# Taking out trains of zero products at four places of a two-block transformer kernel

## The chip, the core and the metric

The kernel runs as one program on one core of a Trainium2 chip. The core has a matrix engine (TensorE, PE in the rows), a vector engine (VectorE, DVE), a scalar engine (ScalarE, ACT), a general engine (GpSimd, POOL), a queue engine (SyncE, SP) and 16 DMA engines. The metric is the device time of one execution in microseconds, as the median of several runs.

## The reference

Two transformer blocks run one after the other on 256 tokens of width 1024, all in float32.

```python
def first_block(x, ...):                       # DEPTH = 2
    for layer in range(DEPTH):
        h = rms_norm(x, mix_pre_g[layer])
        if layer < N_A:
            m = pool_mixer(h, pool_w[layer], pool_scale[layer])
        else:
            q = jnp.matmul(h, w_q[j]) ...
            m = jnp.matmul(stick_breaking_attention(q, k, v) ..., w_o[j])
        x = x + rms_norm(m, mix_post_g[layer])
        h = rms_norm(x, mlp_pre_g[layer])
        x = x + rms_norm(sq_relu_mlp(h, w_up[layer], w_down[layer]), mlp_post_g[layer])
        if layer == N_A - 1:
            kv = jnp.matmul(rms_norm(x, kv_norm_g), w_kv) ...
    return x

def second_block(x, ...):
    hn = rms_norm_2(h, attn_norm_g[l])
    proj = jnp.einsum('bsd,de->bse', hn, w_in[l])
    ...                                        # short convolution, two-map attention, w_out
    y_ffn = hierarchical_moe(hn2, ...)         # 4 groups of 8 experts, d_expert 512
```

The products with zeros that this study is about are no part of it: what they write is never read.

## The kernel before

The 256 tokens are two halves of 128 (`s` is 0 or 1). TensorE runs one long list of products, written out by hand in the order in which it is to run; every wait is a semaphore that another engine raises. The stages, in order, are the pooling mixer, the first feed-forward, the projections to keys, values and queries, the first attention and its output projection, the second feed-forward, the projection with `w_in`, the second attention and convolution with `w_out`, the router, and the experts. Most products work in a split form: a float32 operand is taken as an upper and a lower part, and ScalarE and VectorE make the parts of each weight quarter (`w_hi`, `w_lo`) while TensorE works on others.

At a stage edge TensorE has nothing to multiply: the result of the stage must be normalized by ScalarE and VectorE (a sum of squares, a reciprocal root, a scaled add to `x`), then turned so that channels lie on partitions (`turn_half`, line 820, eight 128 by 128 transposes at line 826, tiles `ps<-consts,x` or `ps<-consts,h`), and then split into `hT` by ScalarE (L1472) and VectorE (L1992) before the next weights can meet it. Between the edges it runs nearly without a pause.

At four such edges, and twice more, the list holds a call of `keep_busy(bank, count)`. It is a train of `count` products of a zero tile with itself (128 by 128 against 128 by 512), written into a bank of PSUM that nobody reads before it is started anew. A train waits for nothing and nobody waits for it. The four edges are named here A (ahead of the first feed-forward, `mlp(0, ...)`), B (ahead of the key and value projection, where `token_half` begins), C (ahead of the second feed-forward, `mlp(1, ...)`) and D (ahead of the projection with `w_in`).

Weights come from memory through a ring of slots on the SP queue. Each load waits until TensorE has used the slot up (`quarters_used`, and `chunks_used` for the experts), or until the split has read it (`lo_ready`). So loads follow TensorE's progress. The page counts 308 MB read in all; the experts' weights are two thirds of it.

Of the kernel before, what the change touches and what calls it, by code (L numbers as in the profile page):

```python
# [172 lines left out]
def build(nc, a, out):  # L173
    ctx = ExitStack()
    with ctx:
# [104 lines left out]
        def wk(b):  # L280
            return ps[:, 4 + b, :]
# [302 lines left out]
        def _(sp):  # L584
# [68 lines left out]
            def opening_pieces():  # L653

                for slot_at, q, used in PIECES:
                    m = MOE_SLOTS.index(slot_at)
                    dst, loaded, _, _ = moe_slot(m, True)
                    c = slice(1024 * q, 1024 * q + 1024)
                    sp.wait_ge(quarters_used, 4 * N_WOUT + used)
                    done = loaded if q == LAST_PIECE[slot_at] else pieces_loaded  # L660
                    sp.dma_start(dst[:, c], up[:, m - BATCH, c]).then_inc(done, 16)

            def experts(g2, i2, first=False, last=False):

                for u in range(MOE_UNROLL):
                    g = g2 * MOE_UNROLL + u
                    opening, closing = first and u == 0, last and u == MOE_UNROLL - 1
                    for c in LOAD_ORDER if opening else range(CPB):
                        m = u * CPB + c
                        place = ring_place(m, first)  # L670
                        dst, loaded, _, _ = moe_slot(m, first)
                        if first and m == 0:

# [118 lines left out]
        def _(pe):  # L792
            mm = nc.tensor.matmul

            def with_upper(out, acts, w, start, act_first=True):

                for q in acts:
                    mm(out, *((q, w) if act_first else (w, q)), start=start and q is acts[0], stop=False, skip_group_check=True)  # L798

            def with_lower(out, act, w, stop, act_first=True):  # L800
                return mm(out, *((act, w) if act_first else (w, act)), start=False, stop=stop, skip_group_check=True)  # L801
# [5 lines left out]
            def upper(n, f, i=0):  # L807

                pe.wait_ge(hi_ready, i * QI + (4 * (n - 1) + f + 1))

            def lower(n, f, i=0):

                pe.wait_ge(lo_ready, i * QI + (4 * (n - 1) + f + 1))

            def keep_busy(bank, count):

                for _ in range(count):
                    mm(ps[:, bank, :], zero_t[:, 0:P], zero_t[:, 0:COLS], start=True, stop=True)  # L818

            def turn_half(src, s, ready, count, bank):  # L820

                pe.wait_ge(ready, count)
                for b in range(2):
                    for i in range(4):
                        k = 4 * (i // 2) + 2 * b + i % 2
                        last = nc.tensor.transpose(ps[:, bank + b, i * P:(i + 1) * P], src[:, s, k:D:KD], ident)
                    last.then_inc(hT_banks, 1)

            def token_half(out, s, turn, n, turn_next=None):

                for f in range(4):
                    w_up, w_dn = parts(n, f)
                    if f == 3 and turn_next:
                        turn_next()
                    if s == 0:
                        upper(n, f)
                    pe.wait_ge(hT_lo_ready, 8 * turn + 4 * s + f + 1)
                    for kk in range(2):
                        k = 2 * f + kk
                        with_upper(out, [q[:, k, s * P:(s + 1) * P] for q in (hT_hi, hT_lo)], w_up[:, kk * COLS:(kk + 1) * COLS], k == 0)  # L840
                    if s == 0:
                        lower(n, f)
                    for kk in range(2):
                        k = 2 * f + kk
                        last = with_lower(out, hT_hi[:, k, s * P:(s + 1) * P], w_dn[:, kk * COLS:(kk + 1) * COLS], k == KD - 1)
                    if s == 1:
                        last.then_inc(quarters_used, 1)
                    elif f == 3:
                        last.then_inc(half_done, 1)
# [12 lines left out]
            def up_quarter(n, f, i=0, first=False, turn=None):  # L862

                w_up, w_dn = (q.rearrange("p (k w) -> p k w", k=KD) for q in parts(n if first else None, f))
                upper(n, f, i)
                for k in range(KD):
                    if turn is not None and k % 2 == 0:
                        pe.wait_ge(hT_lo_ready, 8 * turn + 4 + k // 2 + 1)
                    mm(wk(f), w_up[:, k, :], hT[:, k, :, :], start=k == 0, stop=False, skip_group_check=True)  # L869
                lower(n, f, i)  # L870
                for k in range(KD):
                    last = with_lower(wk(f)[:, 0:T], hT_hi[:, k, :], w_dn[:, k, :], k == KD - 1, act_first=False)
                last.then_inc(quarters_used, 1)
# [43 lines left out]
            def mlp(layer, turn, x_count):  # L917

                n0 = N_MLP[layer]

                def up(j, i):
                    for f in range(4):
                        up_quarter(n0 + 2 * j, f, i)

                def down(j, i, closing=False):

                    n = n0 + 2 * j + 1
                    for f, tokens in ([(f, (s,)) for s in range(TT) for f in range(4)] if closing else
                                      [(f, (0, 1)) for f in range(4)]):
                        if 0 in tokens:  # L930
                            upper(n, f, i)

                            pe.wait_ge(sq_ready, i * (4 * PAIRS) + (32 * layer + 4 * j + f + 1))
                        for s in tokens:
                            for half in range(2):
                                with_upper(acc[:, s, half * COLS:(half + 1) * COLS], [q[:, f, s * P:(s + 1) * P] for q in (aT_hi, aT_lo)],
                                           w_hi[:, f, half * COLS:(half + 1) * COLS], False)
                        if 0 in tokens:
                            lower(n, f, i)
                        for s in tokens:  # L940
                            for half in range(2):
                                last = with_lower(acc[:, s, half * COLS:(half + 1) * COLS], aT_hi[:, f, s * P:(s + 1) * P],
                                                  w_lo[:, f, half * COLS:(half + 1) * COLS], False)
                        if 1 in tokens:
                            last.then_inc(quarters_used, 1)
                        elif f == 3:
                            last.then_inc(half_done, 1)

                for s in range(TT):
                    if s == 1:  # L950
                        keep_busy(7, (8, 17)[layer])
                    turn_half(x, s, x_ready, x_count - 1 + s, 2 * s)
                keep_busy(7, (6, 5)[layer])
                for f in range(4):
                    up_quarter(n0, f, first=True, turn=turn if f == 0 else None)
                for s in range(TT):
                    for half in range(2):
                        mm(acc[:, s, half * COLS:(half + 1) * COLS], zero_t[:, 0:P], zero_t[:, 0:COLS],
                           start=True, stop=True)
                with pe.Fori(0, PAIR_ITERS - 1) as i:  # L960
                    down(0, i)
                    up(1, i)
                    down(1, i)
                    up(0, i + 1)
                down(0, PAIR_ITERS - 1)
                up(1, PAIR_ITERS - 1)
                down(1, PAIR_ITERS - 1, True)


            pe.wait_ge(ident_loaded, 16)  # L970
            mlp(0, 0, 2)
            pe.wait_ge(consts_loaded, 16)


            turn_half(x, 0, x_ready, 3, 0)
            keep_busy(7, 3)
            token_half(wk(0), 0, 1, N_KV, lambda: turn_half(x, 1, x_ready, 4, 2))
            token_half(wk(2), 1, 1, N_KV)
            for f in range(4):
# [118 lines left out]
            for s in range(TT):  # L1098
                for m in range(4, KD):
                    project(m, [s], (N_WO + 1, m % 4) if s == 0 else None)  # L1100

            mlp(1, 2, 6)


# [65 lines left out]
                r, f = (p - 2 - GATED) % 3, (p - 2 - GATED) // 3  # L1170
                return (xc_ready, cu_ready, conv_gated)[r], f + 1

            keep_busy(7, 11)
            turn_half(h, 0, h_ready, 3, 4)
            keep_busy(7, 3)
            token_half(ps[:, 0, :], 0, 3, N_IN)
            turn_half(h, 1, h_ready, 4, 6)
            keep_busy(3, 3)
            token_half(ps[:, 1, :], 1, 3, N_IN)

            for p in range(4, OUT + 4):
# [1406 lines left out]
```

## Time and profile before

| | |
|---|---|
| median of 3 runs | 1082.89 us (1081.24 to 1084.31) |
| profiled execution | 1081.73 us, its span 1079.9 us |
| TensorE busy | 927.9 us, 86% of the span |
| VectorE, ScalarE busy | 507.3 us, 389.4 us |
| mean rate of the DMA engines | 287 GB/s over the span |
| chain that ended last | PE 70%, DMA 17%, DVE 6%, ACT 3% |
| zero products of `keep_busy` (L818) | 78, of 5440 products |
| granted clock, mean | 0.938 of full speed |

The time is that of the whole execution; the span is what lies between the first and the last record of the profile, 1.83 us less. The chain is the work that ended last, followed back from the end: a second taken from an engine that is not on it shortens nothing. The granted clock is the TensorE clock as a share of 2.4 GHz; it has two levels here, 1.00 and 0.50 (1.2 GHz). Where a stretch shows something between, part of it lies at either.

### The profile page before, as it was taken

The numbers are of one execution on the slowest core, as the hardware profiler recorded it, in microseconds if no ns is written. First come the engines' busy times: TensorE is split into PE (matmuls) and PEld (weight loads), VectorE is DVE, ScalarE is ACT, GpSimd is POOL, SyncE is SP. The second block draws the span as 40 slices with busy tenths as digits, with TensorE's granted clock in tenths as the row PEclk, the third lists the DMA queues.
The fourth block names the chain that finished last, engine by engine and source line by source line (L and its number), as shares of the span: only waits on it lengthen the run. The fifth ranks groups of instructions, "written<-read, shape, count | busy, mean of one in ns | idle before, by whom it ended". The sixth has DMA issues, their size and how long they took to land.

```text
span 1079.9 us, 13829 instructions
## 1 busy us (share of the span) xinstructions
PE 927.9 (86%) x5440; PEld 675.7 (63%) x5440; DVE 507.3 (47%) x893; ACT 389.4 (36%) x709; POOL 7.4 (1%) x13
## 2 busy tenths in 40 slices
PE   8999999999999999999999999765674948575657
PEld 7888888789978888888788775223241414141321
DVE  5666666865768656667867852202020010102021
ACT  5555544764766445555655731000010000000000
POOL 1000000000000000000000000000000000000000
PEclk9999999999999999999999999988796888887879
DMA  9845464654233554646346899999999999999997
GB/s 354 302 165 224 165 223 156 210 195 161 79 120 134 188 202 158 223 166 212 107 147 254 307 370 389 427 428 428 428 428 429 426 428 428 428 429 427 429 421 281
DMA packets 71664, 309.86 MB, mean 287 GB/s; under 512 B 3136, under 2 KB 15552, under 8 KB 60608
## 3 DMA queue, kind: packets, MB, share of 16 engines
q1 hardware_dynamic: 71184, 307.61, 72.5%
q0 software_dynamic: 432, 1.57, 0.4%
q8 instruction: 34, 0.56, 0.2%
q14 instruction: 14, 0.11, 0.0%
HBM read 308.13 MB, written 1.05 MB: 286 GB/s over the span
## 4 chain that ended last, share of the span: by engine, by line
PE 70%; DMA 17%; DVE 6%; ACT 3%; issue 2%; SPq 1%; ACTq 0%; DVEq 0%
PE ps L798 19%; DMA ring<-in_w_exp_down 17%; PE ps L801 15%; PE ps L869 11%; PE ps L1299 6%; PE ps L1370 6%; PE ps L1269 6%; PE ps L1308 3%; SPq L737 1%; DVE ring_lo L2012 1%; PE ps L818 1%; DVE w_lo L1998 1%; PE ps L1048 1%; PE ps L1035 0%; DVE hT L1992 0%
## 5 line engine op out<-in xcount | busy, mean ns | idle before, releaser
L1998 DVE TENSOR_TENSOR w_lo<-ring,w_hi 128x1024 fp32r<-128x1024 f32 x156 | 189.4, 1222 | 50.3 <-ACT w_hi L1489 46.1
L1299 PE MATMUL ps<-ring,x 128*32 128x512 f32 x1016 | 130.9, 668 | 74.6 <-DMA ring<-in_w_exp_up 67.0
L1489 ACT ACTIVATE w_hi<-ring 128x1024 fp32r<-128x1024 f32 x158 | 166.2, 1056 | 62.9 <-PE ps L801 62.2
L1299 PEld LDWEIGHTS ps<-ring,x 128*32 128x32 f32 x1016 | 37.5, 121 | 158.2 <-issue 156.7
L869 PE MATMUL ps<-hT,w_hi 128*128 128x512 f32 x496 | 124.2, 392 | 0.8 <-DVE hT L1992 0.7
L1370 PE MATMUL ps<-ring,moe 128*32 128x512 f32 x480 | 68.6, 699 | 55.9 <-DMA ring<-in_w_exp_down 54.3
L869 PEld LDWEIGHTS ps<-hT,w_hi 128*128 128x128 f32 x496 | 89.8, 189 | 18.5 <-issue 1.1
L798 PE MATMUL ps<-w_hi,aT_lo 128*128 128x512 f32 x256 | 99.8, 390 | 0.0
L798 PE MATMUL ps<-w_hi,aT_hi 128*128 128x512 f32 x256 | 99.8, 390 | 0.0
L1370 PEld LDWEIGHTS ps<-ring,moe 128*32 128x32 f32 x480 | 18.8, 126 | 99.7 <-issue 93.8
L801 PEld LDWEIGHTS ps<-hT,w_lo 128*128 128x128 f32 x560 | 75.9, 190 | 4.8
L801 PE MATMUL ps<-hT,w_lo 128*128 128x256 f32 x560 | 78.1, 282 | 0.0
L801 PE MATMUL ps<-w_lo,aT_hi 128*128 128x512 f32 x256 | 69.7, 389 | 0.0
L2532 DVE COPY x<-ps 128x512 f32<-128x512 f32 x8 | 5.5, 692 | 132.3 <-PE ps L1370 132.3
L1269 PEld LDWEIGHTS ps<-moe,h 128*128 128x128 f32 x252 | 61.3, 334 | 5.5 <-issue 4.8
L1579 ACT ACTIVATE rT<-ps 128x256 f32<-128x256 f32 x64 | 24.5, 382 | 106.1 <-PE ps L801 106.1
L1269 PE MATMUL ps<-moe,h 128*128 128x128 f32 x252 | 61.4, 400 | 0.0
L2119 DVE TENSOR_TENSOR rT<-ps,rT 128x256 f32<-128x256 f32 x64 | 27.1, 424 | 62.2 <-ACT rT L1579 62.1
L1879 ACT ACTIVATE moe<-ps 128x512 f32<-128x512 f32 x8 | 4.8, 597 | 140.5 <-PE ps L1348 140.5
L801 PEld LDWEIGHTS ps<-w_lo,aT_hi 128*128 128x128 f32 x256 | 48.0, 188 | 10.0
L798 PEld LDWEIGHTS ps<-w_hi,aT_hi 128*128 128x128 f32 x256 | 48.1, 188 | 9.6
L798 PEld LDWEIGHTS ps<-w_hi,aT_lo 128*128 128x128 f32 x256 | 48.1, 188 | 9.6
(302 smaller groups left out, 1201.8 us busy)
## 6 DMA issues: line engine op xcount, KB each, us to landing
ring<-in_w_exp_gate SPq DMA_DIRECT2D x29, 2048.0 KB, 19.6
ring<-in_w_exp_up SPq DMA_DIRECT2D x29, 2048.0 KB, 20.4
ring<-in_w_exp_down SPq DMA_DIRECT2D x28, 2048.0 KB, 20.1
ring<-in_w_up SPq DMA_DIRECT2D x16, 2048.0 KB, 8.0
ring<-in_w_down SPq DMA_DIRECT2D x16, 2048.0 KB, 7.8
ring<-in_w_kv SPq DMA_DIRECT2D x4, 2048.0 KB, 10.9
ring<-in_w_in SPq DMA_DIRECT2D x3, 2048.0 KB, 8.2
ring<-in_w_in SPq DMA_DIRECT2D x12, 512.0 KB, 6.4
```

The lines of the kernel that those rows point to most:

```text
L737: sp.dma_start(dst, src).then_inc(loaded, 16)
L798: mm(out, *((q, w) if act_first else (w, q)), start=start and q is acts[0], stop=False, skip_group_check=True)
L801: return mm(out, *((act, w) if act_first else (w, act)), start=False, stop=stop, skip_group_check=True)
L869: mm(wk(f), w_up[:, k, :], hT[:, k, :, :], start=k == 0, stop=False, skip_group_check=True)
L1269: last = mm(slot_tokens(k, single), h[:, s, k:D:KD], G[:, s, :], start=(s == 0), stop=(s == TT - 1))
L1299: last = mm(wk(side)[q, :], xgT[:, k, q], weights, start=(k == 0), stop=(k == KD - 1))
L1308: last = mm(acc[:, s, c], S[:, s * P:(s + 1) * P], ysb[:, c], start=False, stop=False, skip_group_check=True)
L1370: last = mm(wk(2 + half)[q, :], actT[:, f, q], w4[:, j, c] if by_rows else w[j][:, f, c], start=(f == 0), stop=(f == 3))
L1489: fn(parts(n if edge else None, f)[0].rearrange("p (k w) -> p k w", k=KD), src, ACT.Copy).then_inc(hi_ready, 1)
L1579: fn(rT[:, f, :], wk(f)[:, T:2 * T], ACT.Copy).then_inc(up_second, 1)
L1998: ve.tensor_tensor(lo, src, hi.bitcast(F32), ALU.subtract).then_inc(lo_ready, 1)
L2119: ve.tensor_tensor(rT[:, f, :], wk(f)[:, 0:T], rT[:, f, :], ALU.add).then_inc(added_or_squared, 1)
```

## The change

The calls at the four edges are taken out, eight trains with 56 zero products: 8 and 6 at A, 3 at B, 17 and 5 at C, 11, 3 and 3 at D. The train of 16 at the start of the program, two short ones in the router stage (4 and 2), and the zero products that clear the accumulators (four in each feed-forward) stay.

```diff
                 for s in range(TT):
-                    if s == 1:
-                        keep_busy(7, (8, 17)[layer])
                     turn_half(x, s, x_ready, x_count - 1 + s, 2 * s)
-                keep_busy(7, (6, 5)[layer])
                 for f in range(4):
                     up_quarter(n0, f, first=True, turn=turn if f == 0 else None)
...
             turn_half(x, 0, x_ready, 3, 0)
-            keep_busy(7, 3)
             token_half(wk(0), 0, 1, N_KV, lambda: turn_half(x, 1, x_ready, 4, 2))
...
-            keep_busy(7, 11)
             turn_half(h, 0, h_ready, 3, 4)
-            keep_busy(7, 3)
             token_half(ps[:, 0, :], 0, 3, N_IN)
             turn_half(h, 1, h_ready, 4, 6)
-            keep_busy(3, 3)
             token_half(ps[:, 1, :], 1, 3, N_IN)
```

On TensorE, edge C reads as follows in the kernel before (L798 and L801 end the attention's output projection, L826 are the transposes, L818 the zero products, L869 the first products of the feed-forward):

```order
523 L798 MATMUL ps<-w_hi,mixT_lo 128x512
524 L801 MATMUL ps<-w_lo,mixT_hi 128x512 x2
525 L826 MATMUL ps<-consts,x 128x128 x8
526 L818 MATMUL ps<-zero_t 128x512 x17
527 L826 MATMUL ps<-consts,x 128x128 x8
528 L818 MATMUL ps<-zero_t 128x512 x5
529 L869 MATMUL ps<-hT,edge_hi_95 128x512 x8
```

and so after the change:

```order
519 L798 MATMUL ps<-w_hi,mixT_lo 128x512
520 L801 MATMUL ps<-w_lo,mixT_hi 128x512 x2
521 L826 MATMUL ps<-consts,x 128x128 x16
522 L869 MATMUL ps<-hT,edge_hi_95 128x512 x8
523 L801 MATMUL ps<-hT,edge_lo_97 128x256 x8
```

The two sets of transposes follow each other in the list; the second still waits for the second half of `x`. Edge A changes in the same way. At edge D, where L801 with `aT_hi` ends the second feed-forward, the list before is

```order
736 L801 MATMUL ps<-w_lo,aT_hi 128x512 x2
737 L818 MATMUL ps<-zero_t 128x512 x11
738 L826 MATMUL ps<-consts,h 128x128 x8
739 L818 MATMUL ps<-zero_t 128x512 x3
740 L798 MATMUL ps<-edge_hi_95,hT 128x512 x4
741 L801 MATMUL ps<-edge_lo_97,hT 128x512 x2
```

and after

```order
729 L801 MATMUL ps<-w_lo,aT_hi 128x512 x2
730 L826 MATMUL ps<-consts,h 128x128 x8
731 L798 MATMUL ps<-edge_hi_95,hT 128x512 x4
732 L801 MATMUL ps<-edge_lo_97,hT 128x512 x2
733 L798 MATMUL ps<-edge_hi_96,hT 128x512 x4
```

The transposes follow the last product of the feed-forward directly, and the first products with `w_in` follow the transposes. No other engine's list changes.

## Rows read from the trace of the kernel before

**Rows 1.** The page, part 2: the granted clock in 40 equal slices, tenths.

```profile
PEclk9999999999999999999999999988796888887879
```

**Rows 2.** Stretches: length, busy time (instructions) by engine, granted clock, DMA share, GB/s.

```profile
30.00:190.00 160.00, 160.00 (x817) 136.74 (x816) 104.78 (x153) 82.39 (x124) 0.00 (x0) 1.00 0.56 201
...
700.00:1030.00 330.00, 216.05 (x1353) 100.14 (x1345) 40.91 (x59) 18.91 (x46) 0.00 (x0) 0.82 1.01 428
```

**Rows 3.** Timeline of TensorE at edge A: start, length, instructions, idle before.

```profile
20.05 1.13 PE L826 MATMUL ps<-consts,x 128*128 128x128 f32 x8 [0.84 <-DVE x L2052]
20.94 2.08 PE L818 MATMUL ps<-zero_t 128*128 128x512 f32 x8
23.91 1.16 PE L826 MATMUL ps<-consts,x 128*128 128x128 f32 x8 [0.88 <-DVE x L2052]
24.82 1.65 PE L818 MATMUL ps<-zero_t 128*128 128x512 f32 x6
27.21 2.45 PE L869 MATMUL ps<-hT,w_hi 128*128 128x512 f32 x8 [0.75 <-DVE hT L1992]
...
30.46 2.00 PE L869 MATMUL ps<-hT,w_hi 128*128 128x512 f32 x8
```

**Rows 4.** Timeline at edge C: TensorE, and the VectorE row that makes `x`.

```profile
328.61 4.12 PE L818 MATMUL ps<-zero_t 128*128 128x512 f32 x17
...
331.13 1.28 DVE L1963 SCALAR_TENSOR_TENSOR x<-mg,rstd,x 128x1024 f32<-128x1024 f32 x1
...
332.56 1.08 PE L826 MATMUL ps<-consts,x 128*128 128x128 f32 x8
...
334.90 2.46 PE L869 MATMUL ps<-hT,edge_hi 128*128 128x512 f32 x8
```

**Rows 5.** Timeline at edge D: TensorE, with one row of its weight loads (PEld).

```profile
512.73 2.70 PE L818 MATMUL ps<-zero_t 128*128 128x512 f32 x11
...
516.41 1.16 PE L826 MATMUL ps<-consts,h 128*128 128x128 f32 x8 [0.99 <-DVE h L2066]
...
518.66 1.17 PE L798 MATMUL ps<-edge_hi,hT 128*128 128x512 f32 x4 [0.39 <-DVE hT L1992]
...
524.35 0.97 PEld L826 LDWEIGHTS ps<-consts,h 128*128 128x128 f32 x8 [0.39 <-DVE h L2066]
...
526.42 1.20 PE L798 MATMUL ps<-edge_hi,hT 128*128 128x512 f32 x4 [0.22 <-DVE hT L1992]
```

**Rows 6.** Timeline of TensorE at edge B.

```profile
205.05 1.05 PE L826 MATMUL ps<-consts,x 128*128 128x128 f32 x8
...
207.83 1.17 PE L798 MATMUL ps<-edge_hi,hT 128*128 128x512 f32 x4 [1.02 <-DVE hT L1992]
```

**Rows 7.** The chain in order of time, among the experts: start, length, piece.

```profile
672.94 7.07 PE ps L1370 x64
...
775.84 8.37 PE ps L1370 x64
...
834.58 9.71 PE ps L1370 x64
```

**Rows 8.** Stretches among the experts where the granted clock falls; columns as in Rows 2.

```profile
745.70:747.80 2.10, 0.00 (x0) 0.00 (x0) 1.40 (x2) 0.60 (x1) 0.00 (x0) 0.99 0.97 406
747.80:756.30 8.50, 0.04 (x4) 0.07 (x6) 3.08 (x2) 0.00 (x0) 0.00 (x0) 0.50 1.01 428
803.90:809.20 5.30, 0.00 (x0) 0.00 (x0) 4.47 (x3) 0.60 (x1) 0.00 (x0) 1.00 1.00 422
809.20:815.00 5.80, 0.00 (x0) 0.02 (x1) 0.00 (x0) 0.00 (x0) 0.00 (x0) 0.50 1.01 429
1002.00:1002.80 0.80, 0.75 (x4) 0.56 (x4) 0.00 (x0) 0.01 (x1) 0.00 (x0) 1.00 1.06 451
1002.80:1003.80 1.00, 0.00 (x0) 0.00 (x0) 0.00 (x0) 0.58 (x1) 0.00 (x0) 0.99 1.00 426
1003.80:1010.70 6.90, 0.00 (x0) 0.00 (x0) 0.00 (x0) 0.00 (x0) 0.00 (x0) 0.50 1.02 432
```

## The prediction

> **What bounds the kernel now.** I read the strip of the granted clock first, because the change takes out work that computes nothing. It stands at 9 for the first 26 slices, that is 27 us each and 700 us in all, and only then shows sevens and eights [rows 1]. So up to the experts TensorE keeps its full clock, and among the experts it loses it again and again. Then I asked for the stretches. In the first feed-forward TensorE is busy for 160.00 of 160 us while the DMA engines run at 0.56 of their time: that stage is TensorE's, and a microsecond lost at its beginning has no gap later in which it could be made up. From 700 to 1030 us it is the other way round: DMA at 1.01 and 428 GB/s, TensorE busy for 216 of 330 us [rows 2]. There the loads bound the time, but a load is issued when TensorE has freed its slot, so the whole train of experts' loads starts later when TensorE comes later. I therefore count a delay at any of the four edges in full at the end.
>
> Next the timelines of the edges. At A, C and D the trains lie where TensorE would wait anyway. At A eight zero products stand between two sets of transposes, and TensorE then still idles 0.88 us for `x`; six more follow the second set, and it still idles 0.75 us for `hT` [rows 3]. At D the train of 11 is over 0.99 us before `h` is there, and the train of 3 behind the transposes 0.39 us before `hT` [rows 5]. At B, 1.02 us idle stand behind the train of 3 [rows 6]. Only at C is it close: VectorE ends the second half of `x` at 331.13 + 1.28 = 332.41 us, and the transposes that wait for it start at 332.56 [rows 4].
>
> **The change part by part.** What is removed as work is worth next to nothing. Seven of the eight trains end before what TensorE waits for is there, so their 39 products cost 0 now; the cover is the norm's chain on ScalarE and VectorE, which takes no notice of the trains. For the 17 at C the most that can be won is 332.56 - 332.41 = 0.15 us, the least 0; I take 0.1.
>
> What the change adds is idleness. TensorE's empty stretch, counted from the moment at which the removed train would have begun to the first products of the next stage, becomes, with one set of transposes in its middle:
> at A 27.21 - 20.94 = 6.3 us (3.0 us until the second transposes) [rows 3],
> at C 334.90 - 328.61 = 6.3 us (3.95 until the transposes) [rows 4],
> at D 518.66 - 512.73 = 5.9 us (3.7 until the transposes) [rows 5].
> At B it is 207.83 - 205.05 = 2.8 us, if the transposes at its beginning are counted as idle, and some 2 us if not [rows 6].
>
> Among the experts the trace shows what such a stretch does. TensorE stops at 745.70, and from 747.80 on its clock is granted at 0.50, 2.1 us later; it stops at 803.90, and the clock falls at 809.20, 5.3 us later. These are the quick and the slow end of the falls after a plain stop. Four transposes in the middle of a wait did not hold it: they run from 1002.00 to 1002.80 at 1.00, and at 1003.80 it stands at 0.50 [rows 8]. A stretch of about 6 us is longer than the slow end at A, C and D, so I expect the clock to fall at all three, somewhere between the middle of the stretch and the first products behind it. B lies between the ends, nearer to the quick one; I take no fall there.
>
> The skill has a rule on the transposes. The Trainium skill, "TensorE: Matmul & The Clock Gate", Part 4 (PE-mode transpose), says that a transpose does not count as busy in the way a product does, and that the full clock does not engage for it. The fall at 1003.80 bears that out [rows 8]; what it would mean for B is a rival below.
>
> The price of a fall is the time that the products behind it take longer until the clock is back. The experts show it on the chain itself: 64 products of L1370 take 7.07 us when the clock has held, and between 8.37 and 9.71 us in the six pieces that follow a long wait [rows 7]. A fall therefore costs 1.30 to 2.64 us of dense work; I take the middle, 1.97 us, since no row speaks for either end at these edges. Three of them are 5.9 us.
>
> Part of this is hidden. The first eight products at A and C wait for `hT` in pairs: they take 2.45 and 2.46 us where the next eight take 2.00 [rows 3, 4], so slower products eat up 0.45 us of waiting at A and 0.46 at C first. At D the first half of the projection ends 0.39 us before the second `h` [rows 5]. That is 1.3 us less, 4.6 us.
>
> The transposes in the middle can be caught too. Eight take 0.91 us (23.91 to 24.82 [rows 3]); at half the clock they would take 0.91 us more, and everything behind waits for them. They stand 3.0, 3.95 and 3.7 us into the stretch and a fall comes after 2.1 to 5.3 us, so I give each an even chance: 3 x 0.91 / 2 = 1.4 us, with 0 and 2.7 us as the ends.
>
> The sum is 5.9 - 1.3 + 1.4 - 0.1 = 5.9 us. The profiled execution took 1081.73 us with a span of 1079.9; it would become 1087.6 with a span of 1085.8. It lies 1.16 us under the median of the runs, 1082.89 us, so the median to expect is 1088.8 us. With all prices at their low end the sum is 3.9 - 1.3 - 0.15 = 2.5 us, with all at the high end 7.9 - 1.3 + 2.7 = 9.3 us: 1085.4 to 1092.2 us.
>
> What is late next: ScalarE and VectorE have their splits ready earlier than needed for these 5 us and then wait for TensorE; at the next edge everything starts by the sum of the falls so far later, nothing else moves.
>
> **The rivals.** First, the clock holds at all three edges: the transposes in the middle, or the shortness of the two halves of the stretch, keep it at 1.00. For it: at A neither half is longer than 3.0 us, and one plain stop among the experts lasted 5.3 us before the clock fell. Against it: the fall 1.0 us behind four transposes, and the quick end of 2.1 us. It decides on whether transposes count as work: if the stretch begins anew behind them, no half is longer than 3.95 us, which is nearer to the middle of the falls than to their slow end, and the clock may survive all six halves. The trains are then covered by waits and the time is 1082.89 - 0.1 = 1082.8 us, no change. That is the other side.
>
> Second, it falls at one or two of the edges only. C and D have the longest plain halves, A the shortest; without A the sum is 2/3 x 5.9 = 4.0 us, 1086.9, and with one edge alone 2 us, 1084.9.
>
> Third, it falls at B as well. By the rule on transposes the whole 2.8 us there count as idle, and that is above the quick end of 2.1 us. The products at B are dense at once, so the whole 1.97 us is paid: 1088.8 + 2.0 = 1090.8 us. Against it: of the stretch between 2.1 and 5.3 us in which a fall can come, 2.8 us covers a fifth.
>
> **How the numbers follow.** About 0.3%, 3.2 us, is what a measurement of this kernel can tell from no change; the bound to the slower side is 1086.1 us. Forecast, three falls: 70 in 100, of them 8 under that bound because several prices are low at once. One or two falls: 12, of them 7 under it. No fall: 6, hardly to be told from before, with 3 for a run that comes out over 0.3% lower by something that I don't see. B as well: 12, all over it. That makes slower 0.80, same 0.17, faster 0.03. The range must leave out no more than 2 in 10: it takes in the forecast's low end and one edge less, and the fourth fall's middle with some more, 1084.5 to 1092.5 us.
>
> **What would show it.** The granted clock at 0.50 for some microseconds between 23 and 33 us, between 331 and 341, and 515 and 525, and at 1.00 around 206 us. The first eight products at A and C longer than 2.45 us. Unchanged ends of `x` and `h` ahead of edge A, and from there on a lag of the same products that grows by about 2 us at A, C and D and not at B, and that is still there, about 6 us, when the experts' loads run at 428 GB/s. The prediction is wrong if the clock stays at 1.00 at these edges, if a fall lasts longer than those among the experts, or if the lag has shrunk by the end.

## The result, and the profile after

The changed kernel takes 1088.33 us in the median of 5 runs (1086.04 to 1090.70), the kernel before 1081.36 us in 5 runs beside it (1081.24 to 1084.31). The ratio is 1.0055, with a 95% interval of 1.0041 to 1.0068: slower by half a percent, 6 us by the ratio. The profiled execution took 1088.33 us, its span is 1086.5 us; that is 6.6 us over the execution shown before.

The page of the changed kernel: busy time and share, and the granted clock in 40 slices.

```profile
PE 928.4 (85%) x5384; PEld 675.2 (62%) x5384; DVE 508.3 (47%) x893; ACT 390.4 (36%) x709; POOL 7.4 (1%) x13
...
PEclk9999999999998999999899999979796988888889
```

TensorE runs 56 products fewer and is busy no shorter. The strip answers to [rows 1]: two eights have come into it, in the slices that hold edges C and D. A slice is 27 us long, so a fall of a few microseconds shows there as one step or, at A, not at all. The stretches show all of them (length, busy time by engine, granted clock, DMA share, GB/s):

```profile
22.30:32.50 10.20, 7.46 (x25) 6.32 (x26) 8.26 (x21) 9.80 (x24) 5.36 (x3) 0.50 1.04 395
32.50:36.00 3.50, 3.50 (x20) 3.05 (x20) 2.20 (x9) 1.66 (x6) 0.00 (x0) 1.00 1.02 413
205.00:213.00 8.00, 6.27 (x32) 5.21 (x31) 7.82 (x20) 6.58 (x18) 0.00 (x0) 1.00 0.39 140
333.00:343.10 10.10, 8.11 (x27) 6.69 (x28) 8.11 (x28) 5.52 (x19) 0.53 (x1) 0.50 0.25 87
520.70:527.40 6.70, 5.82 (x17) 4.68 (x18) 5.22 (x15) 4.34 (x14) 0.00 (x0) 0.50 0.00 0
700.00:1030.00 330.00, 213.83 (x1329) 94.61 (x1330) 44.03 (x61) 17.77 (x42) 0.00 (x0) 0.81 1.01 428
```

At A the clock stands at 0.50 from 22.3 to 32.5 us, at C from 333.0 to 343.1, at D from 520.7 to 527.4, and around B at 1.00. Over half of each spell lies over products (at A from 27.01 us on, 5.5 of 10.2 us), and that is what costs time. The last row answers to the second of [rows 2]: the loads of the experts run at the same 428 GB/s as before, no faster.

The timeline of TensorE at the four edges of the changed kernel (start, length, instructions, idle before), and last the first of the experts' pieces of [rows 7], in its chain (the lines of the program have moved: L1370 is L1363 here):

```profile
19.86 1.14 PE L826 MATMUL ps<-consts,x 128*128 128x128 f32 x8 [0.83 <-DVE x L2045]
23.71 1.97 PE L826 MATMUL ps<-consts,x 128*128 128x128 f32 x8 [2.71 <-DVE x L2045]
27.01 3.75 PE L869 MATMUL ps<-hT,w_hi 128*128 128x512 f32 x8 [1.33 <-DVE hT L1985]
...
32.27 2.11 PE L869 MATMUL ps<-hT,w_hi 128*128 128x512 f32 x8
...
209.75 1.15 PE L798 MATMUL ps<-edge_hi,hT 128*128 128x512 f32 x4 [1.73 <-DVE hT L1985]
...
334.39 1.97 PE L826 MATMUL ps<-consts,x 128*128 128x128 f32 x8 [3.62 <-DVE x L1956]
336.96 3.75 PE L869 MATMUL ps<-hT,edge_hi 128*128 128x512 f32 x8 [0.60 <-DVE hT L1985]
...
520.90 1.97 PE L826 MATMUL ps<-consts,h 128*128 128x128 f32 x8 [3.51 <-DVE h L2059]
523.55 2.04 PE L798 MATMUL ps<-edge_hi,hT 128*128 128x512 f32 x4 [0.68 <-DVE hT L1985]
...
532.91 1.20 PE L798 MATMUL ps<-edge_hi,hT 128*128 128x512 f32 x4 [0.91 <-DVE hT L1985]
...
679.48 7.07 PE ps L1363 x64
```

The reader is to compare lengths with [rows 3 to 6]. Eight transposes take 1.97 us where they took 1.08 to 1.16; the first eight products at A and C take 3.75 us instead of 2.45 and 2.46. To read the lag, take each start from the first transposes of the same trace (19.86 here, 20.05 before). The first products at B then lag by (209.75 - 19.86) - (207.83 - 20.05) = 2.11 us, the first transposes at D by (520.90 - 19.86) - (516.41 - 20.05) = 4.68, the first products of D's second half by (532.91 - 19.86) - (526.42 - 20.05) = 6.68 us. So A adds 2.11 us, C 2.57 and D 2.00 by these marks. That piece of the experts lags by (679.48 - 19.86) - (672.94 - 20.05) = 6.73 us [rows 7]: the 6.6 us of the whole execution are in place when D is over, and nothing is added or made up between D and that piece.

### The profile page after: what moved, and what is told of

It reads as the page before. It is cut to its first block, busy times and chain, and to the rows that moved or that the text cites. A ratio compares the mean times of both kernels' runs of the same rounds, so it can differ in the third digit from the quotient of the medians.

```text
span 1086.5 us, 13717 instructions
## 1 busy us (share of the span) xinstructions
PE 928.4 (85%) x5384; PEld 675.2 (62%) x5384; DVE 508.3 (47%) x893; ACT 390.4 (36%) x709; POOL 7.4 (1%) x13
## 4 chain that ended last, share of the span: by engine, by line
PE 71%; DMA 17%; DVE 6%; ACT 3%; issue 2%; SPq 1%; DVEq 0%; ACTq 0%
PE ps L798 19%; DMA ring<-in_w_exp_down 17%; PE ps L801 15%; PE ps L869 11%; PE ps L1292 7%; PE ps L1363 6%; PE ps L1262 6%; PE ps L1301 3%; SPq L737 1%; DVE ring_lo L2005 1%; DVE hT L1985 1%; DMA kbuf<-in_poolm 1%; DVE w_lo L1991 1%; PE ps L1044 1%; DVE x L1956 0%
## 5 line engine op out<-in xcount | busy, mean ns | idle before, releaser
L1292 PE MATMUL ps<-ring,x 128*32 128x512 f32 x1016 | 134.7, 685 | 70.2 <-DMA ring<-in_w_exp_up 62.6
L1482 ACT ACTIVATE w_hi<-ring 128x1024 fp32r<-128x1024 f32 x158 | 166.2, 1056 | 63.9 <-PE ps L801 63.3
L869 PE MATMUL ps<-hT,w_hi 128*128 128x512 f32 x496 | 125.7, 396 | 1.3 <-DVE hT L1985 1.3
L1363 PE MATMUL ps<-ring,moe 128*32 128x512 f32 x480 | 69.9, 713 | 55.3 <-DMA ring<-in_w_exp_down 53.7
L869 PEld LDWEIGHTS ps<-hT,w_hi 128*128 128x128 f32 x496 | 91.4, 191 | 18.7 <-issue 1.7
L798 PE MATMUL ps<-w_hi,aT_hi 128*128 128x512 f32 x256 | 99.9, 390 | 0.0
L798 PE MATMUL ps<-w_hi,aT_lo 128*128 128x512 f32 x256 | 99.8, 390 | 0.0
L1363 PEld LDWEIGHTS ps<-ring,moe 128*32 128x32 f32 x480 | 19.1, 128 | 100.1 <-issue 95.6
L801 PEld LDWEIGHTS ps<-hT,w_lo 128*128 128x128 f32 x560 | 76.8, 193 | 4.9
L801 PE MATMUL ps<-hT,w_lo 128*128 128x256 f32 x560 | 78.9, 284 | 0.0
L801 PE MATMUL ps<-w_lo,aT_hi 128*128 128x512 f32 x256 | 69.7, 389 | 0.0
L801 PEld LDWEIGHTS ps<-w_lo,aT_hi 128*128 128x128 f32 x256 | 48.1, 188 | 10.0
L798 PEld LDWEIGHTS ps<-w_hi,aT_lo 128*128 128x128 f32 x256 | 48.1, 188 | 9.6
L798 PEld LDWEIGHTS ps<-w_hi,aT_hi 128*128 128x128 f32 x256 | 48.1, 188 | 9.6
```

What stands on the lines that cost most here:

```text
L1292: last = mm(wk(side)[q, :], xgT[:, k, q], weights, start=(k == 0), stop=(k == KD - 1))
L1363: last = mm(wk(2 + half)[q, :], actT[:, f, q], w4[:, j, c] if by_rows else w[j][:, f, c], start=(f == 0), stop=(f == 3))
L1482: fn(parts(n if edge else None, f)[0].rearrange("p (k w) -> p k w", k=KD), src, ACT.Copy).then_inc(hi_ready, 1)
```

## The experiments

The theory: each removed cover lets TensorE's clock fall once, at A, C and D, each fall costs some 2 us of slower products at its own edge, and the three add up. The rivals: the loss isn't local to the edges (it grows or shrinks later, or one fall brings the next); TensorE merely has to be occupied, or needs products to hold its clock; or the kernel before is itself not covered enough. The table gives three marks of each profiled execution, worked out as above: the lag behind the kernel before at the first products of B, at the first transposes of D, and at the first products of D's second half, in us.

| kernel | at B | ahead of D | behind D | median, us (before beside it) | ratio (95%) |
|---|---|---|---|---|---|
| changed kernel | 2.11 | 4.68 | 6.68 | 1088.33 (1081.36) | 1.0055 (1.0041 to 1.0068) |
| the same, after_again | 2.32 | 3.47 | 5.99 | one run, 1087.91 | |
| the same, after_third | 1.33 | 3.35 | 5.11 | one run, 1087.85 | |
| without_A | 1.38 | 1.38 | 1.38 | 1083.79 (1081.75) | 1.0017 (1.0008 to 1.0027) |
| without_B | -0.03 | -0.02 | -0.03 | 1081.84 (1081.75) | 1.0000 (0.9991 to 1.0010) |
| without_C | -0.01 | 1.29 | 1.28 | 1083.73 (1081.75) | 1.0017 (1.0007 to 1.0026) |
| without_D | 0.00 | 0.02 | 2.14 | 1084.00 (1081.75) | 1.0021 (1.0012 to 1.0031) |
| transposes | 0.02 | 0.06 | 0.05 | 1082.30 (1082.29) | 1.0001 (0.9991 to 1.0011) |
| first_trains | 2.20 | 2.20 | 3.56 | 1085.16 (1082.29) | 1.0017 (1.0005 to 1.0028) |
| second_trains | 1.38 | 2.13 | 2.79 | 1085.20 (1082.29) | 1.0027 (1.0014 to 1.0040) |
| half_trains | 0.01 | 0.06 | 0.92 | 1083.41 (1082.29) | 1.0010 (1.0001 to 1.0020) |
| full_cover | 0.00 | -0.01 | -0.02 | 1081.63 (1081.62) | 0.9996 (0.9987 to 1.0005) |

The ratio and the two medians are separate estimates from the same runs; where the runs scatter, as in first_trains, they differ (0.17% and 0.27%).

The marks end at D, and each of the kernels from without_A on was profiled once. Between its last mark and its end, such an execution loses -0.2 to 0.9 us more against the one shown before; first_trains, whose profiled execution is the longest of its ten, loses 2.6 us more (6.14 us in all against a mark of 3.56). That part comes among the experts, also in a kernel without a fall at an edge (0.9 us in without_B); what causes it is not shown. What an edge costs is therefore read from the marks and from the medians, and not from one execution's end.

### One edge at a time

Four kernels, each the kernel before with the trains of one edge taken out. without_A, where `layer` is 0 at edge A:

```diff
-                        keep_busy(7, (8, 17)[layer])
+                        keep_busy(7, (0, 17)[layer])
...
-                keep_busy(7, (6, 5)[layer])
+                keep_busy(7, (0, 5)[layer])
```

> Only the trains at edge A (8 and 6 zero products) are out. Theory, the clock: it is granted at 0.50 for some microseconds around edge A and nowhere else before the experts; the products behind the edge start as before, and the lag behind the kernel before is about 2.1 us from 40 us on to the end, as it was at this edge with all eight trains out. Rival, the lag is not local: a late start makes the loads or the splits worse later on, so that the lag at the end differs from that at 40 us by over 1 us. Second rival, the trains at the other edges only matter once the clock has fallen at A: then this kernel alone gives all the 6.6 us of the change.

The stretches around A and D in its trace:

```profile
20.00:36.00 16.00, 11.85 (x56) 9.85 (x55) 12.11 (x36) 13.44 (x35) 5.37 (x3) 0.79 1.04 404
...
512.00:532.00 20.00, 18.41 (x86) 14.29 (x85) 15.28 (x45) 12.34 (x35) 0.00 (x0) 1.00 0.62 159
```

The clock is lost around A alone, and the lag is 1.38 us at all three marks: it neither grows nor shrinks over 300 us, and it brings no other fall. The size by the marks is not the 2.1 us expected; the medians differ by 2.0.

without_B:

```diff
             turn_half(x, 0, x_ready, 3, 0)
-            keep_busy(7, 3)
             token_half(wk(0), 0, 1, N_KV, lambda: turn_half(x, 1, x_ready, 4, 2))
```

> Only the train of 3 at edge B is out. Theory, the clock: TensorE is idle for about 2 us between the transposes and the products, the clock stays at 1.00, and the time is that of the kernel before within 0.15%. Rival, by the rule on transposes: the 2.8 us count as idle and the clock falls in this kernel, where nothing has shifted edge B; then it costs about 2 us.

```profile
203.00:215.00 12.00, 10.20 (x53) 8.24 (x52) 10.19 (x25) 8.48 (x26) 0.53 (x1) 1.00 0.58 188
```

No fall and no lag; the train at B was worth nothing. The trains of B are out in six of the profiles here (this one, three of the changed kernel, first_trains and second_trains), and in none does the clock fall there.

without_C:

```diff
-                        keep_busy(7, (8, 17)[layer])
+                        keep_busy(7, (8, 0)[layer])
...
-                keep_busy(7, (6, 5)[layer])
+                keep_busy(7, (6, 0)[layer])
```

> Only the trains at edge C (17 and 5) are out. Theory, the clock: granted at 0.50 around 330 to 345 us and nowhere else before the experts, a lag of about 2.6 us from there on to the end, near 0.24%. Rival, the lag is not local: it differs by over 1 us between 345 us and the end, or is near zero because the fall at C in the changed kernel came of the falls before it.

```profile
327.00:348.00 21.00, 16.79 (x86) 14.25 (x85) 17.30 (x47) 12.92 (x39) 0.53 (x1) 0.84 0.36 126
```

without_D:

```diff
-            keep_busy(7, 11)
             turn_half(h, 0, h_ready, 3, 4)
-            keep_busy(7, 3)
             token_half(ps[:, 0, :], 0, 3, N_IN)
             turn_half(h, 1, h_ready, 4, 6)
-            keep_busy(3, 3)
```

> Only the three trains at edge D (11, 3 and 3) are out. Theory, the clock: granted at 0.50 around 516 to 527 us and nowhere else before the experts, a lag of about 2.0 us from there on, 0.18%. Rival, the wait for the second half of h hides a good part of it, as it hides 0.39 us before: a lag under 1 us. The three lags of A, C and D together should be the 6.6 us of the change if the falls are independent of each other.

```profile
512.00:532.00 20.00, 14.89 (x59) 11.80 (x58) 14.15 (x44) 10.44 (x33) 0.00 (x0) 0.83 0.56 146
```

Each shows one fall, at its own edge, and a lag that begins there: 1.3 us at C, half of the 2.6 expected, and 2.1 us at D. The medians lie 2.0, 0.1, 2.0 and 2.3 us above the kernel before; together 6.4 us, against 7.0 us between the medians of the whole change, and by the ratios 0.55% against 0.55%. The rival of a loss that spreads or that needs the other falls is out.

### What holds the clock

In the kernel called transposes every zero product of the eight trains becomes two transposes of the identity.

```diff
+            def turn_idle(count, bank=7):
+                for i in range(2 * count):
+                    nc.tensor.transpose(ps[:, bank, i % 4 * P:(i % 4 + 1) * P], ident, ident)
...
-                        keep_busy(7, (8, 17)[layer])
+                        turn_idle((8, 17)[layer])
```

> Each zero product of the eight trains is replaced by two transposes of the identity (128 by 128, about 0.12 us each), written where the product wrote, so that TensorE is occupied for as long as before. Theory, by the rule on transposes in the Trainium skill (TensorE: Matmul & The Clock Gate, Part 4): an occupied engine is not enough, the clock falls at A, C and D all the same, and the time is that of the kernel without the trains, about 1088 us. Rival: any instruction that occupies TensorE holds the clock, and the time is that of the kernel before, within 0.15%.

Its stretches around A, C and D, then its timeline at C:

```profile
20.00:36.00 16.00, 14.13 (x94) 12.07 (x94) 12.08 (x36) 13.42 (x35) 5.38 (x3) 1.00 1.04 404
327.00:348.00 21.00, 20.75 (x135) 18.07 (x135) 17.77 (x50) 13.89 (x41) 0.53 (x1) 1.00 0.36 126
512.00:532.00 20.00, 18.19 (x103) 15.06 (x102) 15.03 (x45) 12.23 (x36) 0.00 (x0) 1.00 0.53 143
```

```profile
327.52 1.05 PE L831 MATMUL ps<-consts,x 128*128 128x128 f32 x8
328.41 3.88 PE L823 MATMUL ps<-consts 128*128 128x128 f32 x34
332.19 1.15 PE L831 MATMUL ps<-consts,x 128*128 128x128 f32 x8
333.18 1.25 PE L823 MATMUL ps<-consts 128*128 128x128 f32 x10
334.63 2.46 PE L874 MATMUL ps<-hT,edge_hi 128*128 128x512 f32 x8 [0.19 <-DVE hT L1997]
```

At C there is nothing but transposes from 327.52 to 334.4, and the clock stands at 1.00 throughout; the ratio is 1.0001. The theory took its rule, that a transpose does not count as busy in the way a product does, from the Trainium skill (TensorE: Matmul & The Clock Gate, Part 4), and it fell: the measurement decides, and at these edges float32 transposes held the clock as products do. The rival held here; that any occupation of TensorE does it everywhere is not shown.

Two kernels keep only one side of the transposes' trains. first_trains keeps those ahead of them; at B and D the calls behind the transposes, as without_B and without_D show them, are out too:

```diff
-                keep_busy(7, (6, 5)[layer])
+                keep_busy(7, (0, 0)[layer])
```

> The trains ahead of the transposes stay (8 at A, 17 at C, 11 at D), those behind them are out (6 at A, 3 at B, 5 at C, 3 and 3 at D). If transposes do not count, TensorE is without products for 4.4 us at A (22.8 to 27.2), 2.4 at C, 3.5 at D, 2.8 at B. Theory: the clock falls at A in most runs and at D in some, and at B and C not; 2 to 4 us over the kernel before. Rival: transposes count, no stretch is over 2.4 us, nothing falls and the time is that of before within 0.15%.

```profile
20.00:36.00 16.00, 12.92 (x59) 10.87 (x60) 11.98 (x34) 12.80 (x35) 5.37 (x3) 0.79 1.04 403
...
327.00:348.00 21.00, 19.71 (x106) 16.34 (x105) 17.71 (x50) 14.46 (x39) 0.53 (x1) 1.00 0.43 159
512.00:532.00 20.00, 17.02 (x74) 13.56 (x73) 14.58 (x42) 11.79 (x35) 0.00 (x0) 0.91 0.59 158
```

It lost the clock at A and D and kept it at C, 2.20 and 1.36 us by the marks, and the runs lie between 1080.84 and 1087.87 us. The theory held. The rival fell: although transposes can hold the clock, pauses of 0.87 and 2.14 us on either side of eight of them were enough for a fall at A. second_trains keeps those behind them, except B's:

```diff
-                        keep_busy(7, (8, 17)[layer])
+                        keep_busy(7, (0, 0)[layer])
...
-            keep_busy(7, 11)
```

> The trains behind the transposes stay (6 at A, 5 at C, 3 and 3 at D), those ahead of them are out (8 at A, 17 at C, 11 at D), and B's too. TensorE is then without products for 3.9 us at A (20.9 to 24.8), 4.8 at C, 4.6 at D. Theory: the clock falls at C and D in most runs and at A in many, but the trains behind the transposes run at the half level and bring it back sooner, so the loss is under that of the whole change: 2 to 5 us. Rival: a train just ahead of the products is enough to hold it, and the time is that of before.

```profile
20.00:36.00 16.00, 13.28 (x62) 11.30 (x62) 12.11 (x36) 13.40 (x35) 5.38 (x3) 0.79 1.03 404
...
327.00:348.00 21.00, 17.38 (x93) 15.12 (x91) 17.52 (x47) 13.99 (x39) 0.53 (x1) 0.92 0.37 134
512.00:532.00 20.00, 16.28 (x73) 12.95 (x72) 15.42 (x45) 11.85 (x35) 0.00 (x0) 0.91 0.56 147
```

All three edges lost it, but at C and D for a smaller part of the same stretch than in without_C and without_D (0.92 and 0.91, against 0.84 and 0.83), and the steps are 1.38, 0.75 and 0.66 us: part of the slow time fell on zero products. That isn't free either. At C the slow train ends late and the products behind it start late, though they run at full speed again (2.00 us for eight):

```profile
335.18 2.17 PE L818 MATMUL ps<-zero_t 128*128 128x512 f32 x5
337.19 2.00 PE L869 MATMUL ps<-hT,edge_hi 128*128 128x512 f32 x8
```

The five zero products took 2.17 us instead of 1.42 and left no gap, and the products start 2.58 us behind the kernel before where 1.38 had been lost until then. Neither side alone does the work of both.

half_trains keeps all trains at half their length:

```diff
-                        keep_busy(7, (8, 17)[layer])
+                        keep_busy(7, (4, 9)[layer])
-                keep_busy(7, (6, 5)[layer])
+                keep_busy(7, (3, 3)[layer])
...
-            keep_busy(7, 11)
+            keep_busy(7, 6)
```

(and every train of 3 becomes one of 2).

> All trains stay at their places but with half the products (4 and 3 at A, 2 at B, 9 and 3 at C, 6, 2 and 2 at D). No stretch without products is longer than about 3 us (at A 21.9 to 24.8 with the transposes in it, at C 330.7 to 333.4, at D 514.1 to 517.3), and half of what removing them takes away is still there. Theory: mostly under the stop after which the clock fell among the experts at the quickest and far under its slow end, so the clock holds at A and falls now and then at C or D; 0 to 2 us over the kernel before. Rival: only full cover holds it, and the time is that of the kernel without trains, 6 us more.

```profile
512.00:532.00 20.00, 17.07 (x75) 13.16 (x74) 14.64 (x44) 11.47 (x34) 0.00 (x0) 0.91 0.57 150
...
518.00:521.30 3.30, 2.96 (x7) 1.82 (x6) 3.21 (x11) 2.49 (x8) 0.00 (x0) 0.50 0.00 0
```

In the profiled execution the clock held at A and C and fell at D for a short time, 0.86 us by the marks; the median is 1.1 us over that of before. The fall at 518.0 came when the longest pause, 2.14 us, was over and TensorE had been working again since 516.79. Half the cover saves most, but not all.

full_cover goes the other way and fills what idle time was left; besides these lines the train of 3 at B becomes one of 6, and the one behind D's first transposes one of 4:

```diff
-                        keep_busy(7, (8, 17)[layer])
+                        keep_busy(7, (11, 16)[layer])
-                keep_busy(7, (6, 5)[layer])
+                keep_busy(7, (8, 6)[layer])
...
-            keep_busy(7, 11)
+            keep_busy(7, 14)
```

> The trains are made longer until hardly any of the idle time at the edges is left: 11 and 8 at A, 6 at B, 16 and 6 at C, 14, 4 and 3 at D (the 17 at C become 16, since the end of the 17 was within 0.15 us of x). Theory: the clock holds at all edges already in the kernel before, so more cover gives nothing: the same time within 0.15%, at most 0.1 us less from C. Rival: the kernel before loses its clock at an edge in some of its runs, and those are its longer times (up to 1084.7 us); then the median here is lower by up to 1 us and the longest times are gone.

The ratio is 0.9996 (0.9987 to 1.0005). Its longest run took 1083.40 us, that of the kernel before beside it 1083.90, so the longer runs are no falls at the edges that more cover would cure. No version beats the kernel before.

### The same kernel again

Two more executions of the changed kernel, with no edit.

> The changed kernel once more, for the steps of its lag at the edges. Theory: falls at A, C and D and not at B, as in its first profile, each worth 1.3 to 2.7 us, but not the same as in the first profile, since where the fall begins differs from run to run; the sum of the steps is the time above the kernel before within 1 us. Rival: the step belongs to the edge, 2.1 us at A, 2.6 at C, 2.0 at D again.

> As after_again, one more execution: other sizes of the three steps by the theory, the same by the rival.

Each has the three falls and none at B, but with other steps: A 2.11, 2.32 and 1.33 us, C 2.57, 1.15 and 2.02, D 2.00, 2.52 and 1.76. The sums, 6.68, 5.99 and 5.11 us, are 5.9 us in the mean. The rival of a fixed price for each edge is out; one step, 1.15 us, lies under the 1.3 expected. The executions took 6.6, 6.2 and 6.1 us more than the one shown before; the last two differ from their sums by 0.2 and 1.0 us, which came among the experts.

## Why the prediction was right

**The removed work cost nothing.** It held: 56 products fewer, and only C shows a gain. C's second transposes lag by (334.39 - 19.86) - (332.56 - 20.05) = 2.02 us, B's products by 2.11, so the train of 17 had cost 0.09 us; 0.1 was in the sum.

**The clock falls at A, C and D and not at B.** It held in all three executions of the changed kernel. without_A, without_C and without_D each show the fall with the trains of that edge alone taken out, so it needs no other fall. For B the reason was weaker than it looked. The quick end of 2.1 us misses falls that the kernel before shows:

```profile
848.00:855.60 7.60, 7.60 (x34) 7.38 (x33) 0.15 (x1) 1.14 (x4) 0.00 (x0) 1.00 0.99 423
855.60:857.10 1.50, 0.02 (x1) 0.02 (x1) 0.97 (x4) 0.38 (x1) 0.00 (x0) 0.97 1.10 470
857.10:860.00 2.90, 2.89 (x16) 0.88 (x20) 0.00 (x0) 0.00 (x0) 0.00 (x0) 0.50 0.97 412
```

TensorE is busy throughout, stops at 855.6, and by 857.1, at most 1.5 us later, the clock has fallen. At B it stops for 1.73 us, longer than that, and keeps its clock in all six profiles. So the forecast for B was right in part by luck, and neither the length of one pause nor an engine that was busy ahead of it says alone whether the clock falls; what else decides stays open.

**The price.** The term for slower products was 1.97 us a fall, 1.3 us of it hidden over the three, 4.6 us in the sum. Measured in the first profile it is 6.1 us: at A the first products start with no lag, (27.01 - 19.86) - (27.21 - 20.05) = -0.01 us, so all 2.11 us come behind them. At C they start with 2.25 us (336.96 against 334.90, less the first transposes' starts), and the lag is 4.68 us afterwards, 2.43 us more; at D they start with 5.08 us, and it becomes 6.68 us, 1.60 more. This term was too small by 1.5 us for that execution, which had long falls at A and C; with the 1.3 us of hiding added back it is 2.5 us a fall, inside the range of 1.30 to 2.64 and above its middle. The hiding itself was there: eight products at half the clock took 3.75 us in the row at A, 1.75 more than the 2.00 of eight that wait for nothing [rows 3] but only 1.30 more than the 2.45 before, so 0.45 us of waiting was eaten up as the sum had it.

**The transposes.** They were caught at all three edges in that execution, where an even chance was given, but cost less than the 0.91 us each: 0.0 us at A (23.71 to 27.01 is 3.30 us, as 23.91 to 27.21 was [rows 3]), 2.25 - 2.02 = 0.23 at C, 5.08 - 4.68 = 0.40 at D. The step that failed is "everything behind waits for them": between the transposes and the products stands the making of `hT` by ScalarE and VectorE. ScalarE in the changed kernel (L1465 makes `hT`, L1482 splits weights), at A and at C:

```profile
22.66 2.01 ACT L1482 ACTIVATE w_hi<-ring 128x1024 fp32r<-128x1024 f32 x2
24.55 2.18 ACT L1465 ACTIVATE hT<-ps,packed 128x128 fp32r<-128x128 f32 x8
...
336.40 1.14 ACT L1465 ACTIVATE hT<-ps,packed 128x128 fp32r<-128x128 f32 x4 [0.23 <-PE ps L826]
```

At A it splits weights until 24.55 and then makes `hT` without a wait, so slower transposes, begun at 23.71, delay nothing. At C it has no such work and waits 0.23 us for them, which is the 0.23 us that the products lose; at D it waits for them too. The term was 1.4 us and measured 0.6. The two misses have opposite signs, so the sum came out at 6.7 where 5.9 stood. In the mean of the three executions the price is 5.6 us where 4.6 stood and the transposes cost 0.4 where 1.4 stood: that 5.9 came out to a tenth there is luck.

**The carry to the end.** It held up to the experts: the lag of 1.38 us of without_A is the same at marks 300 us apart, and that of the changed kernel is 6.68 us behind D and 6.73 at the first of the pieces in [rows 7]. Among the experts the loads run at 428 GB/s as before. Single executions take between 0.2 us less and 2.6 us more there; but the medians of without_A, without_C and without_D lie above the kernel before by no less than the marks (2.0, 2.0 and 2.3 us against 1.38, 1.28 and 2.14), so the delay reached the end.

**The rivals.** That the clock holds was refuted, yet its premise, that transposes count, is what the kernel of transposes shows; eight transposes in a stretch of 6 us, as at A, C and D, still did not hold it. The fall at B by the rule on transposes did not come, in six profiles, and the rule doesn't hold for these transposes. The fall 1.0 us behind four of them [rows 8] had been read as its proof; it fits as well with a stretch that was mostly idle. Fewer than three falls did not occur in the three profiles of the changed kernel. The chances named for slower add up to 0.79, where 0.80 stands; nothing hangs on it.

## What to carry to other kernels

Work that computes nothing can be worth time when it stands in idle gaps of an engine whose clock falls after a pause: look at the granted clock of the stretch behind a gap before a filler is taken out, and at the same products' length at either level for its price. Here transposes of a constant did it as well as products, and both sides of a short piece of real work in the gap had to be filled. A filler that doesn't prevent the fall runs slowly itself and can delay the work behind it. Test each filler by itself: of the four edges here three pay about 2 us each, and the fourth, with a gap of some 2 us, nothing.

## What the runs showed of the hardware that was not expected

Trains of float32 transposes held TensorE's clock at 1.00 over 6.9 us without a product (327.5 to 334.4 us), with a ratio of 1.0001 to trains of products. The clock at A fell 1.3 us after the first transposes had ended (19.86 + 1.14 = 21.0 to 22.3 us), sooner than the 2.1 us that had been read among the experts as the quick end. A fall can also come when work has begun again: with half the trains it came at 518.0 us at D, 1.2 us after TensorE had taken up its work at 516.79. And the price of one and the same gap is not fixed: the same kernel paid 1.15 to 2.57 us at C in three executions.
